# A hybrid encoder layer on one core: the second score pass on the first's stationary operand, and a new order of splits in the fused stage

## What was changed

The low part of k now covers all 128 rows (both copies of the 64 channels), and the second score matmul takes the same 128-row `q_split` as the first. On GpSimd the norm's root stands ahead of the split of k. On ScalarE the splits of the next q and k stand at the start of the step. On VectorE the split of q stands behind the second pair's reductions and the statistics, and the split of w_out and the second half of the residual stand behind the normalisation.

```diff
--- before.py
+++ after.py
@@ -619,7 +619,7 @@
         w_hi, w_lo = sb("wo_hi", [P, KT, D], F32R), sb("wo_lo", [P, KT, D], F32R)
         q_raw, k_raw = sb("q_raw", [2 * DH, NH, P]), sb("k_raw", [2 * DH, NKV, BAND])
         q_split = sb("q_split", [2 * DH, NH, P], F32R)
-        k_hi, k_lo = sb("k_hi", [2 * DH, NKV, BAND], F32R), sb("k_lo", [DH, NKV, BAND], F32R)
+        k_hi, k_lo = (sb(n, [2 * DH, NKV, BAND], F32R) for n in ("k_hi", "k_lo"))
         v_sb = sb("v", [P, 2, 3, KVW])
         s_sb = sb("s", [P, NKV, GH, BAND])
         mx, nm, es, esum, rs, den = (sb(n, [P, NKV, GH]) for n in ("mx", "nm", "es", "esum", "rs", "den"))
@@ -777,7 +777,7 @@
                 b, kv = u // NKV, u % NKV
                 cols = slice(0, tiles(b) * P)
                 pool.wait_ge(qk_hi_done, 2 * u + 2)
-                pool.tensor_tensor(k_lo[:, kv, cols], k_raw[:DH, kv, cols], k_hi[:DH, kv, cols].bitcast(F32), ALU.subtract).then_inc(k_lo_done, 1)
+                pool.tensor_tensor(k_lo[:, kv, cols], k_raw[:, kv, cols], k_hi[:, kv, cols].bitcast(F32), ALU.subtract).then_inc(k_lo_done, 1)
 
             def f_low(j):
                 pool.wait_ge(f_hi_done, j + 1)
@@ -797,10 +797,10 @@
                 pool.tensor_tensor(t, y, y, ALU.mult).then_inc(root_done, 1)
 
             def step(s, even, i):
+                if even and is_tile(i - 2):
+                    root(i - 2)
                 if is_unit(s + 2):
                     k_low(s + 2)
-                if even and is_tile(i - 2):
-                    root(i - 2)
                 if not even and is_tile(i):
                     f_low(i)
 
@@ -861,6 +861,8 @@
                 act.activation(out, ps[:, E], ACT.Copy).then_inc(hT_out, 1)
 
             def step(s, even, i):
+                if is_unit(s + 2):
+                    qk_high(s + 2)
                 if even and is_tile(i - 1):
                     o_high(i - 1)
                 if even and is_tile(i - 2):
@@ -868,8 +870,6 @@
                 if is_unit(s):
                     pt_out(s, 0)
                     pt_out(s, 1)
-                if is_unit(s + 2):
-                    qk_high(s + 2)
                 if not even and is_tile(i):
                     f_high(i)
                 if is_unit(s + 1):
@@ -969,24 +969,25 @@
                     add_max(s + 1, (0, 1))
                 if even and is_tile(i - 1):
                     o_low(i - 1)
-                if is_unit(s + 2):
-                    q_low(s + 2)
                 if even and is_tile(i - 2):
                     seed(i - 2)
                 if is_unit(s + 1):
                     add_max(s + 1, (2, 3))
                     statistics(s + 1)
-                if -1 <= s < WP - 1:
-                    wo_low(s + 1)
+                if is_unit(s + 2):
+                    q_low(s + 2)
                 if even and is_tile(i - 2):
                     norm(i - 2)
                 if even and is_tile(i - 3):
                     logits_out(i - 3)
                 if not even and is_tile(i - 1):
                     residual(i - 1, 0)
-                    residual(i - 1, 1)
                 if is_unit(s + 1):
                     normalise(s + 1)
+                if -1 <= s < WP - 1:
+                    wo_low(s + 1)
+                if not even and is_tile(i - 1):
+                    residual(i - 1, 1)
 
             dve.wait_ge(const_in, 32)
             over_steps(step)
@@ -1003,7 +1004,7 @@
                     wait(pe, added, n - 1)
                     out = ps[:, A[n % 2], keys]
                     pe.matmul(out, q_split[:, head], k_hi[:, kv, keys], start=True, stop=False)
-                    pe.matmul(out, q_split[:DH, head], k_lo[:, kv, keys], start=False, stop=True).then_inc(s_mm, 1)
+                    pe.matmul(out, q_split[:, head], k_lo[:, kv, keys], start=False, stop=True).then_inc(s_mm, 1)
 
             def turn(u, i):
                 n, kv = turned[u] + i, u % NKV
```

## The computation

```python
h = rmsnorm(x, norm_mix)
z = h @ w_in                       # Fourier channels, Q (8 heads of 64), K and V (2 heads of 64)
f = fourier_mix(z_fourier)         # FFT over positions and channels, then a linear map per group
# banded attention, blocks of 128 queries against up to 3 blocks of 128 keys
s = einsum(q, k) * DH**-0.5 + bias # float32, 4 query heads share one key head
m = max(max(s), sink)
p = exp(s - m) / (sum(exp(s - m)) + exp(sink - m))
x = x + concat(f, p @ v) @ w_out
x = x + expert_choice_moe(rmsnorm(x, norm_ffn))
y = rmsnorm(x, norm_final)
```

## The kernel as it stood

| | before |
|---|---|
| time, median of 3 runs | 3253.2 us (3247.04 to 3254.98) |
| the profiled execution's own time | 3260.93 us |
| its span in the profile | 3259.3 us |
| PE busy, share of the span | 2871.8 us, 88% |
| PE weight loads (PEld) | 2459.2 us, 75% |
| DVE / ACT / POOL busy | 1438.8 / 1193.3 / 370.4 us |
| mean granted TensorE clock | 0.937 |
| first and last score matmul (L1005) start | 621.5 / 1381.6 us |
| 700 to 1030 us: PE busy, clock | 284.99 of 330 us, 0.91 |
| 1030 to 1360 us: PE busy, clock | 279.48 of 330 us, 0.93 |

### Profiler output for the unedited kernel

The page is one execution under the profiler, slowest core; times in us unless marked ns, Lnnn a source line. Parts: engine busy times, 40 slices in busy tenths (PEclk is TensorE's granted clock), DMA queues, the critical chain, the costliest instruction groups (busy, mean ns, idle before and its releaser), DMA issues. The chain is left out here.

```text
span 3259.3 us, 41227 instructions
## 1 busy us (share of the span) xinstructions
PE 2871.8 (88%) x15039; PEld 2459.2 (75%) x15039; DVE 1438.8 (44%) x2698; ACT 1193.3 (37%) x2059; POOL 370.4 (11%) x406
## 2 busy tenths in 40 slices
PE   7999868578888888845999999999999999999990
PEld 5888767445565555534999999999999999999980
DVE  3221166344444444456454444544444444544334
ACT  3221144334344443411433443433434344334324
POOL 0000000011111111110101111111111111011100
PEclk9999989779899989966999999999999999999995
DMA  5121232332332222232445544454544444455428
GB/s 164 70 96 71 66 118 81 105 88 87 91 97 79 88 79 86 67 121 72 155 138 164 166 140 141 158 167 136 154 154 152 151 148 156 138 162 167 144 76 291
DMA packets 229019, 406.08 MB, mean 125 GB/s; under 512 B 11435, under 2 KB 75724, under 8 KB 228940
## 3 DMA queue, kind: packets, MB, share of 16 engines
q1 hardware_dynamic: 204460, 340.05, 30.7%
q0 software_dynamic: 24480, 65.02, 8.5%
HBM read 322.20 MB, written 82.83 MB: 124 GB/s over the span
## 5 line engine op out<-in xcount | busy, mean ns | idle before, releaser
L1128 DVE TENSOR_TENSOR we_lo<-we_raw,we_hi 128x1024 fp32r<-128x1024 f32 x384 | 467.1, 1224 | 603.8 <-ACT we_hi L1123 603.2
L106 PE MATMUL p_psum<-p_xT_hi,we_hi 128*128 128x384 f32 x2048 | 693.0, 338 | 0.0
L108 PE MATMUL p_psum<-p_xT_hi,we_lo 128*128 128x384 f32 x2048 | 685.3, 335 | 0.0
L107 PE MATMUL p_psum<-p_xT_lo,we_hi 128*128 128x384 f32 x2048 | 685.0, 334 | 0.0
L1123 ACT ACTIVATE we_hi<-we_raw 128x1024 fp32r<-128x1024 f32 x384 | 401.2, 1057 | 7.7 <-DMA we_raw<-w_gate 7.5
L107 PEld LDWEIGHTS p_psum<-p_xT_lo,we_hi 128*128 128x128 f32 x2048 | 384.7, 188 | 0.6
L106 PEld LDWEIGHTS p_psum<-p_xT_hi,we_hi 128*128 128x128 f32 x2048 | 384.4, 188 | 0.6
L108 PEld LDWEIGHTS p_psum<-p_xT_hi,we_lo 128*128 128x128 f32 x2048 | 384.4, 188 | 0.0
L106 PE MATMUL p_psum<-we_hi,p_hid_hi 128*128 128x512 f32 x768 | 300.2, 391 | 0.0
L108 PE MATMUL p_psum<-we_hi,p_hid_lo 128*128 128x512 f32 x768 | 299.0, 389 | 0.0
L107 PE MATMUL p_psum<-we_lo,p_hid_hi 128*128 128x512 f32 x768 | 298.8, 389 | 0.0
(11 more groups left out here) (216 smaller groups left out, 4316.7 us busy)
## 6 DMA issues: line engine op xcount, KB each, us to landing
we_raw<-w_gate SPq DMA_DIRECT2D x32, 2048.0 KB, 7.7
we_raw<-w_up SPq DMA_DIRECT2D x32, 2048.0 KB, 7.9
we_raw<-w_down SPq DMA_DIRECT2D x32, 2048.0 KB, 8.6
zT<-p_z SPq DMA_DIRECT2D x54, 256.0 KB, 2.0
p_x<-x POOLq DMA_DIRECT2D x6, 2048.0 KB, 8.1
p_q_raw<-zT SPq DMA_DIRECT2D x96, 128.0 KB
p_wo_raw<-x SPq DMA_DIRECT2D x24, 512.0 KB, 7.6
h<-p_wo_raw SPq DMA_DIRECT2D x24, 512.0 KB, 6.9
```

The lines of the kernel that those rows point to most:

```text
L106: pe.matmul(out, lhi, rhi, start=first, stop=False)
L107: pe.matmul(out, lhi, rlo, start=False, stop=False)
L108: return pe.matmul(out, llo, rhi, start=False, stop=last)
L1128: dve.tensor_tensor(self.lo[:, n % self.HL, ks], self.raw[:, n % self.RAW, ks], self.hi[:, n % self.HL, ks].bitcast(F32), ALU.subtract).th ...
```

## Expected

TensorE was taken to set the fused stage's pace, with two holes per tile. Scores 54 us plus holes 108 us made 162 us; less about a sixth, 135 us saved: 3118 us, range 3075 to 3180.

## On the chip

The kernel now needs 7.2% less time.

The kernel after takes 3017.76 us (median of 4 runs, 3015.72 to 3019.0) against 3254.09 us before, a ratio of 0.9276 with a 95% interval from 0.926 to 0.9292: 236.3 us less. Nearly the whole difference lies in the fused stage: the products with v, the last work of each tile's attention, start first and last at 650.0 and 1154.6 us instead of 658.2 and 1396.4 us. Over 23 tile steps that is 21.94 us per tile instead of 32.10. (The profiled execution of the kernel before took 3260.93 us, 6.8 more than the median, so its per-tile figures can be up to 0.3 us too long.)

What follows compares the result with a forecast made beforehand.

Steps and rivals of the forecast that it cites:

- The order of the splits: Fused stage: with the splits moved, reductions start once their scores are there; 4.9 us over 22 tiles, 108 us saved.
- the two waits per tile: TensorE waiting before the products with v in odd steps (2.74 us), for the second norm in even steps (2.16 us).
- The scores: Score matmuls in the fused stage: with 128 rows throughout, 384 matmuls gain at least 0.14 us each, about 54 us.
- The sixth taken off for new waits: Off the 162 us: faster TensorE sooner reaches products with v and second scores, which hang on ScalarE's and VectorE's chain.
- The way to a slower kernel: Score gap not the row change, ScalarE's split delays evacuations 1.15 us in 48 units: 55 us more, 3308 us; chance 0.03.

## Review

### Why the prediction was right in its direction and wrong in its size

**What happened.** The change made the kernel 236.3 us faster (3254.1 to 3017.8), and 135 us were forecast. The main cause is the new order of the splits: alone it saves 168.7 us, by taking away the two stretches per tile in which TensorE idled (the holes, together 4.57 us per tile) and with them the low TensorE clock that followed most of them. The 128-row operand alone saves 57.3 us.

**The order of the splits, about 108 us forecast: mechanism and size hold.** The prediction took the two waits per tile, 2.74 and 2.16 us, as gone. TensorE's idle time was 4.57 us per tile between 700 and 1100 us, 105 us over 23 tile steps, and after the change it is 0.0. What made them is shown in part: with the splits on ScalarE alone put back behind the evacuations (the copies of the transposed softmax out of PSUM) the kernel takes 3034.6 us, and with VectorE's split alone put back ahead of the second pair's reductions 3020.4 us, against 3017.8. So neither old place alone makes the holes; that the two together do without the rest of the old order was not run. For the even step the prediction also named the split of k on GpSimd ahead of the norm's root; in the trace of before the root starts at 1000.52 us with its input ready at 1000.24, so that part was 0.28 us, and VectorE's split of q, ending 0.04 us before the norm's first step there, was the larger delay. GpSimd's order was not tried alone.

**The scores, 54 us forecast: right mechanism, undersized.** The gap was read as a weight load that is not overlapped where the stationary rows change from 128 to 64 and back; with the rows alone changed it closed. The spacing of 512-column projection matmuls, 0.23 us, stood in for 384-column scores. They now start 0.17 us apart, and the matmul behind each pair of heads gains too. The rows are worth 2.90 us per tile with the order in place: 67 us.

**The clock, not in the sum at all: this is the step that failed most.** The prediction counted a hole as the time in which TensorE stands still. The granted clock was 0.91 on average from 700 to 1100 us, and the products with v behind a hole took 4.24 us at 0.65, against 2.80 at 1.00 afterwards. With products that nothing reads in both holes of the kernel before, the clock went to 1.00 and the kernel became 36.5 us faster while doing more work; with them in one hole alone the clock stayed at 0.91 and nothing was gained (3266.1 us). The whole cost goes by subtraction: 32.10 us per tile before, less 4.57 idle, less the 24.84 us of the kernel with the new order alone, leaves 2.69 us, 62 us in all. An estimate from the clock itself is near it: at a mean of 0.91, 0.09 of 32.10 us is given up, 2.9 us per tile, if all of it falls on busy time. Of the 62 us, 36.5 us are shown directly; some 0.5 us per tile more went into longer holes in that run; the remainder was not isolated.

**The sixth taken off for new waits, 27 us: this failed too, none came.** A faster TensorE was expected to catch up with ScalarE's and VectorE's chain. It does not: it shows no idle time in 400 us of the fused stage.

The sum closes: 135 us forecast, 27 not lost, 62 of clock, 13 more in the scores, 3 less in the holes, is 234 of 236.3 us.

**The way to a slower kernel.** It hung on the gap in the scores having another cause, and on ScalarE's early splits holding up the evacuations by 1.15 us in each unit. The gap closed with the rows. The splits run while ScalarE has nothing to evacuate: in one tile of the kernel after they start at 883.87 and at 892.90 us, and behind them ScalarE still waits 3.06 us for TensorE's transposes and 0.83 us for the products with v. Putting them back costs 16.8 us.

### What to carry to other kernels

A hole on TensorE cost its length here and, behind most holes, a low clock as well, so price it with the granted clock of the stretch that follows, and compare the same instruction at both levels. A low-priority split that waits for another engine should not stand ahead of work on the critical chain; here moving either end of such a pair was nearly enough, the other moves in place. Keep the number of stationary rows the same from one matmul to the next where a second copy of the operand makes that possible, and take the spacing from a row of the same columns.

### What the runs showed of the hardware

- With two idle stretches per tile (2.14 and 2.75 us in the one shown, of some 32 us) the mean granted clock was 0.91. Not every hole had a low stretch behind it (1.00 behind the one of 2.14 us, 0.65 behind the one of 2.75). Filling the second of them left the mean at 0.91, with the low clock on the matmuls behind the other (0.43 us apart instead of 0.23); filling both brought 1.00.
- A second matmul on the same stationary operand saved no load: 15039 weight loads for 15039 matmuls before and after. Where the rows stay at 128 the load is hidden whether the operand is the same or a new one (0.17 to 0.18 us between starts in both cases).
- GpSimd's split of k takes as long for 128 rows as for 64: its median was 1.52 us in the old order with either number of rows, and 1.00 us in the new order with either. So its rows did not set its time; what in the new order shortened it was not isolated.
